# Second output projection as seven block products in two halves of the channels, inside the gated stage's loop

## The chip, the cores and the metric

The kernel runs on one core of one Trainium2 chip. The metric is the device time of one execution in microseconds (us). Times of before are the median of three runs.

## The reference, cut to what matters

A trunk of two layers over x (2048 tokens x 1024 channels), all in float32. The second layer is a gated MLP:

```python
uv, z = p[..., :2 * SG_WIDTH], p[..., 2 * SG_WIDTH:]      # p = h @ w_in_o, SG_WIDTH = 2048
uv = gelu(uv); u, v = uv[..., :SG_WIDTH], uv[..., SG_WIDTH:]
v = layer_norm(v, g_ln, b_ln)
mixed = einsum('gij,bnjgc->bnigc', w_s, v in chunks of 128 tokens) + b_s
g = u * mixed * silu(z)                                    # 2048 tokens x 2048 channels
y = g @ w_out_o                                            # 2048 x 1024
x = x + gate * rms_norm(y, g_post)
```

The change concerns the last two lines for this layer.

## The kernel before

**Matmuls.** Every float32 product is made from operands split in a rounded part ("hi") and a rest ("lo"): hi x hi, hi x lo and lo x hi, so three TensorE instructions of 512 columns for each 128 x 128 x 512 block. ScalarE makes the hi (a Copy), POOL or DVE the lo (a subtraction).

**Stages.** First layer; its output projection (`out_*` with l = 0); the v stage (`v_*`, L2404 to L2568); the gated stage (`uz_*`, L2770 to L3038); the second output projection (`out_*` with l = 1). Each engine runs its own program in order and waits on semaphores.

**The v stage** makes v = gelu(h @ w_v) in four blocks (n) of 512 columns, each of 16 token tiles (p). PE makes a tile in PSUM (24 matmuls), ScalarE's `evac` (L2452) takes it to one of four buffers `vev[p % 4]`, SyncE's `store` (L2420) writes it to DRAM. `evac` of tile p waits until the store of tile p - 4 has landed (L2455), and PE's tile p waits for `evac` of p - 2 (L2535). In the last block SyncE issues, right behind the store of p = 0, the four loads `pair_load` of the first unit's weights (L2440), and from p = 9 on loads of `part_load`. Meanwhile POOL makes `part_sums` (L2643 to L2679): for each half of the tokens and each of four kk, ten (second half: thirteen) sums of 128 x 512 in the buffer `tq`, which go to the scratch `hc` by DMAs that POOL issues itself. `tq` lies where `wpr`, the target of `pair_load`, lies, so `pair_load` waits until these DMAs have landed (L2731).

**The gated stage** is a loop of units: h, a half of the tokens (0, 1), and 16 channel tiles of u and z. A unit is a 2 x 2 block product by Strassen's scheme (Winograd's form): seven products k = 0 to 6 (`product`, L2980), each of 12 matmuls, into banks (2 + u, 4, 5, 6, 5, 6, 2 + u); products 4, 5 and 6 accumulate onto what lies there, after DVE (`zu2`, `zu3`, `zT`, `uT`, L2934 to L2962) has taken the sum before out. After product 3 come 8 matmuls of `mixed` (16 instructions in the trace). In a unit POOL makes for the next unit three sums (L2742 to L2745), a fourth (L2750) and seven lo parts (L2768), each subtraction after ScalarE's hi part, which waits for this unit's product k (L2759), since the operand buffer `wc` is single. SyncE's program of a unit is `pair_load` x4 (each waits for a certain lo part, L2734), `store` of the unit before, and `load_v`. Between h = 0 and h = 1 the 28 operand tiles of the moving side are exchanged: `part_load` (a ring of six buffers, DMA), `part_hi` (ScalarE), `part_lo` (DVE); 12 of them in the last unit of h = 0 ("ending"), 16 in the first unit of h = 1 ("opening").

**The second output projection** loads 16 weight tiles and their split, makes four token tiles together while these come in (L2340 to L2358), then twelve tiles (L2362 to L2380) with 96 matmuls each: 1536 matmuls. Per token tile ScalarE squares (L2254), POOL makes 1/rms (two small operations, L2292 and L2294), DVE scales with the gate (L2319) and adds x (L2323), SyncE stores.

Of the kernel before, what the change touches and what calls it, by code (L numbers as in the profile page):

```python
# [62 lines left out]
def emit(nc, a, out):  # L63
# [12 lines left out]
    hc = scratch("hc", (2, 7, 4, P, 512))  # L76

    with ExitStack() as ctx:
# [1974 lines left out]
        def attn_sp(sp):  # L2053
# [37 lines left out]
            def last_store():  # L2091
# [16 lines left out]
                    wr=at("owr0", X0 + 60 * K, [P, 2, D]), gr=at("ogr0", X0 + 56 * K, [P, 2, 512])),  # L2108
               dict(h=at("ow_h1", H0, [P, CT, D], F32R), lo=at("ow_l1", H0 + 64 * K, [P, CT, D], F32R),
                    f=at("of_1", X0 + 16 * K, [P, 1, CT, P]), fh=at("of_h1", X0 + 32 * K, [P, 2, CT, P], F32R),  # L2110
                    fl=at("of_l1", X0, [P, 2, CT, P], F32R),
                    gh=at("og_h1", X0 + 8 * K, [P, 2, 512], F32R), gl=at("og_l1", X0 + 12 * K, [P, 2, 512], F32R),
                    x=at("oxt1", X0 + 48 * K, [P, 2, D]), y=at("oy1", X0 + 24 * K, [P, 2, D]),
                    wr=at("owr1", X0 + 58 * K, [P, 2, D]), gr=at("ogr1", X0 + 66 * K, [P, 2, 512]))]
# [31 lines left out]
        def out_sp(sp, l, out, between=None, before=None, after=None):  # L2146
# [11 lines left out]
            for k in range(OK[l]):  # L2158
                c = o_c(l, k)
                if k == 2 + 2 * l and before:  # L2160
                    before()
                if l and k == 5:
                    sp.wait_ge(s_pp, E_pp + 7 * NU_)
                    sp.wait_ge(s_zst, E_zst + 16 * NU_)
                    fetch_f(4, 0)
# [4 lines left out]
                if l:  # L2170
                    sp.wait_ge(s_zst, E_zst + 16 * (k + 1))
# [57 lines left out]
        def out_act(act, l, between=None, after=None):  # L2229
            o = O_W[l]  # L2230
            for k in range(OK[l]):
                if l and k < 2:
                    continue
                if l and k == 4:
                    act.wait_ge(s_zmu, E_zmu + 4 * NU_)
                if not l or k > 2:
                    out_act_w(act, l, k)
                out_act_g(act, l, k)
# [35 lines left out]
        def out_pool(pool, l, between=None):  # L2274
            o = O_W[l]
            for k in range(OK[l]):
                c = o_c(l, k)
                pool.wait_ge(s_ofh, o_f(l, O_G) - OK[l] + k + 1)
                if l and k == 0:
                    pool.wait_ge(s_pp, E_pp + 7 * (NU_ - 1) + 2)  # L2280
# [30 lines left out]
        def out_dve(dve, l, between=None, after=None):  # L2311
            o = O_W[l]
            for k in range(3 * l, OK[l]):
                out_dve_w(dve, l, k)
# [21 lines left out]
        def out_pe(pe, l):  # L2336
# [3 lines left out]
            for k in range(OK[l]):  # L2340
# [3 lines left out]
                for t in (0, 2, 3, 1) if l and k == 0 else range(O_G):  # L2344
                    if l == 0 and k == 0 and t == 3:
                        pe.wait_ge(s_oa, MH * NP_ * 2 + (E_oa + 3))
                    if l and k == 0:
                        last_evicted(pe, t)
# [70 lines left out]
        def v_sp(sp):  # L2419
# [151 lines left out]
        NU_ = 2 * CT  # L2571
        H_AT = ((0, 0), (0, 2), (0, 3), (4, 2), (4, 3), (4, 1), (4, 0))
# [22 lines left out]
        s_hse, E_hse = s_mst, 8 * NT  # L2595
        s_hch, E_hch = s_mkf, NT
# [23 lines left out]
        def cnt(j, per, add=0):  # L2620

            h, i, u = j
            return i * (2 * per) + ((CT * h + u) * per + add)

        def unit_loop(eng, pair):
            for h in range(2):
                pair(h, 0)
                with eng.Fori(1, CT // 2 - 1) as i:
                    pair(h, i)
                pair(h, CT // 2 - 1)  # L2630
# [8 lines left out]
        def part_of(m):  # L2639

            return (0, 1 + m // 4, m % 4) if m < 16 else (1, (m - 16) // 4, m % 4)
# [38 lines left out]

        def ring(m):
# [8 lines left out]
        def part_load(sp, m):  # L2690
            half, idx, kk = part_of(m)
# [6 lines left out]
            sp.dma_start(tile[:, :], hc[half, idx, kk]).then_inc(landed, 16)  # L2698

        def part_hi(act, m):  # L2700
            half, idx, kk = part_of(m)
            tile, landed, value, last = ring(m)
            act.wait_ge(landed, value)
            if half:
                act.wait_ge(s_pp, E_pp + 7 * (CT - 1) + idx + 1)
# [4 lines left out]
        def part_lo(dve, m):  # L2710
            half, idx, kk = part_of(m)
# [14 lines left out]
        def pair_load(sp, j, ahead, wait=True):  # L2726
# [3 lines left out]
            if not wait:  # L2730
                sp.wait_ge(s_tqs, E_tqs + 256)  # L2731
# [482 lines left out]
```

## Time and profile before

| | us |
|---|---|
| median of 3 runs (2997.35 to 3000.93) | 2997.48 |
| the profiled execution, its own time | 2995.26 |
| its span in the trace | 2993.5 |
| TensorE busy in it | 2888.2 (96%) |
| mean granted TensorE clock | 0.986 |

The trace lists instructions by engine with start and duration; a matmul's duration overlaps with the next one's, so that what one costs is the distance of two starts. "Idle before" in square brackets names what the engine waited for. SPq is SyncE's queue of DMA requests.

### The profile page before, as it was taken

How to read it: one execution, taken by the hardware profiler on the slowest of the kernel's cores; microseconds unless marked ns; L12 is line 12 of the kernel's file. 1: busy time of each engine (PE TensorE's matmuls, PEld its weight loads, DVE VectorE, ACT ScalarE, POOL GpSimd, SP SyncE). 2: the span in 40 equal slices, each digit the busy share in tenths (PEclk: the TensorE clock that was granted, in tenths of full speed). 3: DMA queues.
4: the chain of work that ended last, by engine and by line, in shares of the span. 5: the costliest groups of instructions: out<-in, count | busy, mean ns of one | idle time of the engine just before them, and what ended most of it. 6: DMA issues, size and time to landing. Idle time of an engine off the chain costs nothing.

```text
span 2993.5 us, 48838 instructions
## 1 busy us (share of the span) xinstructions
PE 2888.2 (96%) x16164; PEld 2403.8 (80%) x16164; DVE 1602.7 (54%) x2733; ACT 1350.0 (45%) x2410; POOL 1162.0 (39%) x1134
## 2 busy tenths in 40 slices
PE   4999999999999999999999999999998999999998
PEld 3768888788788888887887888888886888888887
DVE  6577777765677777774336222255556555532111
ACT  4652254555555555553236111265656656532111
POOL 0211111356333333332330772086765767623221
PEclk8999999999999999999999999999998999999999
DMA  7233355597211111113653332243235332244231
GB/s 266 73 127 103 102 164 163 166 285 208 83 56 57 56 57 56 57 56 100 211 175 123 130 150 88 95 131 101 95 102 179 99 101 95 91 165 158 93 104 56
DMA packets 285737, 357.66 MB, mean 119 GB/s; under 512 B 20196, under 2 KB 190308, under 8 KB 285063
## 3 DMA queue, kind: packets, MB, share of 16 engines
q1 hardware_dynamic: 282536, 344.43, 35.2%
q0 software_dynamic: 3072, 11.54, 0.9%
q8 instruction: 78, 1.28, 0.2%
q14 instruction: 51, 0.42, 0.1%
HBM read 241.99 MB, written 113.90 MB: 119 GB/s over the span
## 4 chain that ended last, share of the span: by engine, by line
PE 82%; issue 5%; DVE 4%; POOL 4%; ACT 3%; DMA 2%; SPq 1%; DVEq 0%; POOLq 0%; ACTq 0%
PE PS L3006 6%; PE PS L3007 6%; PE PS L3008 6%; PE PS L342 4%; PE PS L2372 4%; PE PS L2374 4%; PE PS L2373 4%; PE PS L344 4%; PE PS L343 4%; PE PS L1793 4%; PE PS L1771 4%; PE PS L2540 3%; PE PS L2542 3%; PE PS L2541 3%; PE PS L1794 2%
## 5 line engine op out<-in xcount | busy, mean ns | idle before, releaser
L3006 PE MATMUL PS<-hTh,wc 128*128 128x512 f32 x896 | 354.3, 395 | 15.5 <-issue 13.9
L3007 PE MATMUL PS<-hTl,wc 128*128 128x512 f32 x896 | 350.7, 391 | 0.0
L3008 PE MATMUL PS<-hTh,wc 128*128 128x512 f32 x896 | 350.4, 391 | 0.0
L342 PE MATMUL PS<-hTh,whi 128*128 128x512 f32 x640 | 257.9, 403 | 1.5 <-DVE hTl L296 1.1
L344 PE MATMUL PS<-hTh,wlo 128*128 128x512 f32 x640 | 250.4, 391 | 0.0
L343 PE MATMUL PS<-hTl,whi 128*128 128x512 f32 x640 | 250.1, 391 | 0.0
L2768 POOL TENSOR_TENSOR wc<-wpr,wc 128x512 fp32r<-128x512 f32 x128 | 176.7, 1380 | 179.8 <-ACT wc L2764 179.8
L1874 ACT ACTIVATE pb__164<-PS,nm,rq 128x512 f32<-128x512 f32 x256 | 197.3, 779 | 104.0 <-DVE nm L1937 104.0
L2372 PE MATMUL PS<-ow_h,of_h 128*128 128x512 f32 x576 | 224.4, 390 | 1.5 <-DVE oy L2323 1.4
L2374 PE MATMUL PS<-ow_h,of_l 128*128 128x512 f32 x576 | 224.1, 389 | 0.0
L2373 PE MATMUL PS<-ow_l,of_h 128*128 128x512 f32 x576 | 224.1, 389 | 0.0
L2319 DVE SCALAR_TENSOR_TENSOR oy<-PS,small,gate 128x1024 f32<-128x1024 f32 x32 | 41.1, 1283 | 329.8 <-POOL small L2294 329.7
L3006 PEld LDWEIGHTS PS<-hTh,wc 128*128 128x128 f32 x896 | 169.4, 189 | 52.6 <-issue 17.3
L1881 ACT ACTIVATE pt<-PS 128x512 fp32r<-128x512 f32 x256 | 139.5, 598 | 155.1 <-PE PS L1771 155.1
L2540 PE MATMUL PS<-vsh,hTh 128*128 128x512 f32 x512 | 199.8, 390 | 2.0 <-DVE vsl L2490 1.5
L2542 PE MATMUL PS<-vsh,hTl 128*128 128x512 f32 x512 | 199.2, 389 | 0.0
L2541 PE MATMUL PS<-vsl,hTh 128*128 128x512 f32 x512 | 199.2, 389 | 0.0
L3008 PEld LDWEIGHTS PS<-hTh,wc 128*128 128x128 f32 x896 | 169.3, 189 | 35.4
L3007 PEld LDWEIGHTS PS<-hTl,wc 128*128 128x128 f32 x896 | 169.5, 189 | 34.2 <-issue 0.2
L2039 POOL TENSOR_TENSOR diag<-ident,rinv 128x128 f32<-128x128 f32 x64 | 37.8, 591 | 390.3 <-PE PS L1781 285.5
L1793 PE MATMUL PS<-pt,mvh 128*128 128x512 f32 x512 | 185.4, 401 | 1.1 <-DVE pt L1950 1.1
L2286 POOL TENSOR_TENSOR of_l<-of,of_h 128x1024 fp32r<-128x1024 f32 (+1 forms) x24 | 84.1, 3502 | 240.2 <-ACT of_h L2247 240.2
(305 smaller groups left out, 7127.5 us busy)
## 6 DMA issues: line engine op xcount, KB each, us to landing
wpr<-wuz SPq DMA_DIRECT2D x128, 256.0 KB, 3.3
projT<-pev SPq DMA_DIRECT2D x80, 256.0 KB, 2.7
xt<-x SPq DMA_DIRECT2D x8, 2048.0 KB, 8.3
mw<-wmod SPq DMA_DIRECT2D x64, 256.0 KB, 2.8
oxt<-x SPq DMA_DIRECT2D x32, 512.0 KB, 4.7
sg_v<-vev SPq DMA_DIRECT2D x64, 256.0 KB, 2.4
vm<-sg_v SPq DMA_DIRECT2D x32, 512.0 KB, 3.8
sgT<-mT SPq DMA_DIRECT2D x32, 512.0 KB, 3.5
```

The costliest lines, as they stand in the source:

```text
L342: pe.matmul(PS[:, bank, :], w[1][:, s, k, :], hTh[:, k, b], start=(k == 0), stop=False)
L343: pe.matmul(PS[:, bank, :], w[1][:, s, k, :], hTl[:, k, b], start=False, stop=False)
L344: mm = pe.matmul(PS[:, bank, :], w[2][:, s, k, :], hTh[:, k, b], start=False, stop=(k == KD - 1))
L1793: pe.matmul(PS[:, 6, :], vh[:, tok], pt[:, k, :, :].rearrange("p a q -> p (a q)"), start=(k == 0), stop=False)
L2372: pe.matmul(o, w["fh"][:, u, k, :], w["h"][:, k, c], start=(k == 0), stop=False)
L2373: pe.matmul(o, w["fh"][:, u, k, :], w["lo"][:, k, c], start=False, stop=False)
L2374: mm = pe.matmul(o, w["fl"][:, u, k, :], w["h"][:, k, c], start=False, stop=(k == OK[l] - 1))
L2540: pe.matmul(o, hTh[:, k, tok], vsh[:, k, :], start=(k == 0), stop=False)
L2541: pe.matmul(o, hTh[:, k, tok], vsl[:, k, :], start=False, stop=False)
L3006: pe.matmul(o, wc[:, k, 0, kk, :], hh, start=(kk == 0 and not onto), stop=False, skip_group_check=onto)
L3007: pe.matmul(o, wc[:, k, 0, kk, :], hl, start=False, stop=False, skip_group_check=onto)
L3008: mm = pe.matmul(o, wc[:, k, 1, kk, :], hh, start=False, stop=(kk == 3), skip_group_check=onto)
```

## The change

The second output projection is no longer a stage of its own. The loop of units gets two more passes, h = 2 and h = 3, one for each half (1024) of the 2048 channels, of 8 units with 256 tokens each. A unit is again seven products of 12 matmuls; the moving operand is now the projection's weight in seven block combinations, of which four are made ahead (`out_sums`, POOL, behind `part_sums`, through `tq`), and the stationary one is the gated result, read back from `sgT`. Pass 2 stores its y to the scratch `half_y`; pass 3 loads and adds it, and does squares, 1/rms, scale and residual per token tile s of the pair within the units. The exchange of 28 operand tiles happens three times (into h = 1, 2, 3), with its requests in another order. `pair_load` of the first unit now waits until `out_sums` is through.

In pass 3 the work of a unit j is, beside the products: DVE adds the stored half (`add_p`) behind the sums of products 3, 4 and 5, scales (`scale`, two operations for each token tile s) and adds x1 (`add_x`, two operations); those for tile 0 of the unit before come in the midst of unit j, `scale(before(j), 0)` between `zu2` and `zu3`. ScalarE does `squares` (two operations for a tile), POOL `rstd` (three small operations for a tile). All of `scale`, `add_x` and `add_p` (but for one) have two operands in SBUF. Product 4 waits for `zu3` as before.

The core of the diff, by function:

```diff
@@ v_sp
             for p in range(NT):
                 store(NV - 1, p)
                 if p == 0:
-                    pair_load(sp, (0, 0, 0), 0, False)
+                    pair_load(sp, (0, 0, 0), range(4), True)
@@ unit_loop
+        PAIRS = (CT // 2, CT // 2, NT // 4, NT // 4)
+            for h in range(4):
+                unit((h, 0, 0))
+                unit((h, 0, 1))
+                with eng.Fori(1, PAIRS[h] - 1) as i:
+                    unit((h, i, 0))
+                    unit((h, i, 1))
+                unit((h, PAIRS[h] - 1, 0))
+                unit((h, PAIRS[h] - 1, 1))
@@ out_sums
+        def out_sums(pool):
+
+            b11, b12, b21, b22 = (tq[:, j, :] for j in range(4))
+            for n in range(8):
+                q, kk = divmod(n, 4)
+
+                def sum_(m, dst, x, y, ready):
+                    pool.wait_ge(*ready)
+                    pool.tensor_tensor(dst, x, y, ALU.subtract).then_inc(s_tw, 1)
+                pool.wait_ge(s_tqs, E_tqs + 256 + 48 * n)
+                for m in range(2):
+                    pool.dma_start(tq[:, 2 * m:2 * m + 2, :], a["woo"][8 * q + kk + 4 * m].rearrange("p (j c) -> p j c", j=2)
+                                   ).then_inc(s_tqs, 16)
+                sum_(1, b11, b12, b11, (s_tqs, E_tqs + 256 + 48 * n + 32))
+                sum_(2, b12, b22, b12, (s_tw, E_tw + 4 * n + 1))
+                sum_(3, b22, b22, b11, (s_tw, E_tw + 4 * n + 2))
+                sum_(4, b21, b21, b22, (s_tw, E_tw + 4 * n + 3))
+                pool.wait_ge(s_tw, E_tw + 4 * n + 4)
+                pool.dma_start(hw[q, kk], tq[:, :, :]).then_inc(s_tqs, 16)
@@ pair_load
+        def pair_load(sp, j, ns, first=False):
+
+            if first:
+                sp.wait_ge(s_tqs, E_tqs + 256 + 48 * 8)
...
@@ uz_sp, unit
+                parts(ending, 0, 6)
+                if not is_last(j):
+                    pair_load(sp, after(j), (0, 1))
+                if h > 1 and before(j)[0] == 2:
+                    store_y(before(j), 1)
+                if h == 3:
+                    load_p(j, 1)
+                parts(opening, 12, 18)
+                if not is_last(j):
+                    pair_load(sp, after(j), (2, 3))
+                parts(opening, 18, 22)
+                if not first and before(j)[0] < 2:
                     store(before(j))
+                elif h > 1:
...
+                parts(ending, 6, 12)
+                parts(opening, 22, 28)
+                if not is_last(j) and after(j)[0] < 2:
+                    load_v(after(j))
@@ uz_pool
             part_sums(pool)
+            out_sums(pool)
...
+                for k in range(7):
+                    if not is_last(j):
                         pair_lo(pool, j, 1, k)
                         if k == 1:
                             pair_last(pool, j, 1)
+                    if k == 0 and j[0] == 3 and before(j)[0] == 3:
+                        rstd(before(j), 0)
+                    if k == 4 and j[0] == 3:
+                        rstd(j, 1)
@@ uz_act, unit
+                parts(opening, 12)
+                if h == 3 and before(j)[0] == 3:
+                    squares(before(j), 0)
...
                 hi(4)
+                if h == 3:
+                    squares(j, 1)
@@ uz_dve, unit
                 dve.tensor_tensor(zu2[:, :], PS[:, 4, :], zu2[:, :], ALU.add).then_inc(s_zu, 1)
+                parts(ending, 0)
+                if h == 3 and before(j)[0] == 3:
+                    scale(before(j), 0)
                 dve.wait_ge(s_zu, E_zu + cnt(j, 2, 1))
                 dve.wait_ge(s_pp, E_pp + cnt(j, 7, 3))
                 dve.tensor_tensor(zu3[:, :], PS[:, 5, :], zu2[:, :], ALU.add).then_inc(s_zu, 1)
+                if h == 3 and before(j)[0] == 3:
+                    add_x(before(j), 0)
+                parts(opening, 16)
...
                 dve.tensor_tensor(zT[1][:, :], PS[:, 6, :], zu3[:, :], ALU.add).then_inc(s_zc22, 1)
+                if h == 3:
+                    add_p(j, 1, 1)
...
+                if h == 3:
+                    add_p(j, 0, 1)
+                    scale(j, 1)
...
+                        dve.tensor_tensor(uT[0][:, :], PS[:, 2 + u, :], yp[:, 0, 0:512], ALU.add).then_inc(s_c11, 1)
+                        add_x(j, 1)
@@ the engines' programs
-            out_sp(sp, 1, out, before=last_store)
-            out_pool(pool, 1)
-            out_act(act, 1)
-            out_dve(dve, 1)
-            out_pe(pe, 1)
```

## Rows read from the trace of the kernel before

**Rows 1.** The page: busy time, share of the span and instructions of each engine
```profile
PE 2888.2 (96%) x16164; PEld 2403.8 (80%) x16164; DVE 1602.7 (54%) x2733; ACT 1350.0 (45%) x2410; POOL 1162.0 (39%) x1134
```
**Rows 2.** Timeline of PE: start us, duration us; two distant matmuls, then the projection's ends
```profile
1549.92 0.39 PE L2372 MATMUL PS<-ow_h,of_h 128*128 128x512 f32 x1
...
1568.28 0.39 PE L2372 MATMUL PS<-ow_h,of_h 128*128 128x512 f32 x1
...
2636.18 0.39 PE L2352 MATMUL PS<-ow_h,og_h 128*128 128x512 f32 x1
...
2985.39 0.39 PE L2374 MATMUL PS<-ow_h,of_l 128*128 128x512 f32 x1
```
**Rows 3.** Timeline of POOL in the v stage: store of one kk, next sum; end
```profile
1657.03 1.00 POOL L2671 DMA_DIRECT2D hc<-tq  x1 [0.31 <-POOL tq L2656]
1661.73 1.28 POOL L2656 TENSOR_TENSOR tq<-hTh 128x512 f32<-128x512 f32 x1 [3.70 <-DMA hc<-tq]
...
1819.55 0.71 POOL L2679 DMA_DIRECT2D hc<-tq  x1
1869.27 1.29 POOL L2742 TENSOR_TENSOR wsx<-wpr 128x512 f32<-128x512 f32 x1 [49.01 <-DMA wpr<-wuz]
```
**Rows 4.** DMA issues, 1450 to 2994 us: KB each, median us from issue to landing
```profile
hc<-tq POOLq DMA_DIRECT2D x4, 512.0 KB, 3.2
sg_v<-vev SPq DMA_DIRECT2D x64, 256.0 KB, 2.4
```
**Rows 5.** Timeline of SyncE's queue, last block of the v stage
```profile
1864.43 1.87 SPq L2736 DMA_DIRECT2D wpr<-wuz  x4
```
**Rows 6.** Timeline of ScalarE, same block: the evacuation of tile 6
```profile
1896.06 0.60 ACT L2456 ACTIVATE vev<-PS 128x512 f32<-128x512 f32 x1 [4.84 <-PE PS L2542]
```
**Rows 7.** Timeline of PE: `mixed` ahead of the exchange, its pauses, `mixed` behind it
```profile
2273.12 1.95 PE L3025 MATMUL PS<-sw,vm 128*128 128x128 f32 x16
...
2301.41 0.77 PE L3006 MATMUL PS<-hTh,wc 128*128 128x512 f32 x1 [9.72 <-issue]
...
2315.29 0.77 PE L3006 MATMUL PS<-hTh,wc 128*128 128x512 f32 x1 [3.99 <-issue]
...
2334.46 1.95 PE L3025 MATMUL PS<-sw,vm 128*128 128x128 f32 x16
```
**Rows 8.** Timeline of PE: two pauses elsewhere, and the matmuls behind the first
```profile
1391.78 0.76 PE L2352 MATMUL PS<-ow_h,og_h 128*128 128x512 f32 x1 [2.54 <-issue]
1392.34 0.63 PE L2353 MATMUL PS<-ow_l,og_h 128*128 128x512 f32 x1
1392.77 0.63 PE L2354 MATMUL PS<-ow_h,og_l 128*128 128x512 f32 x1
...
1573.82 0.44 PE L309 MATMUL PS<-ident,xt 128*128 128x128 f32 x2 [2.94 <-DVE oy L2323]
```
**Rows 9.** Timelines of DVE and POOL, second unit: neither waits
```profile
1975.21 1.67 DVE L2972 TENSOR_TENSOR mT<-mT,zT 128x512 f32<-128x512 f32 x1
...
1974.53 1.80 POOL L2768 TENSOR_TENSOR wc<-wpr,wc 128x512 fp32r<-128x512 f32 x1
1976.30 1.74 POOL L2768 TENSOR_TENSOR wc<-wsx,wc 128x512 fp32r<-128x512 f32 x1
```
**Rows 10.** Timelines of DVE and POOL in a steady unit of h = 1
```profile
2519.50 0.69 DVE L2939 TENSOR_TENSOR zu<-PS,zu 128x512 f32<-128x512 f32 x1 [2.03 <-PE PS L3008]
...
2518.49 1.30 POOL L2768 TENSOR_TENSOR wc<-wpr,wc 128x512 fp32r<-128x512 f32 x1
```
**Rows 11.** Timeline of all engines, the tail
```profile
2985.82 1.02 ACT L2254 ACTIVATE oy<-PS 128x1024 f32<-128x1024 f32 x1 [20.64 <-PE PS L2374]
2987.01 0.19 POOL L2292 TENSOR_TENSOR small<-small 128x1 f32<-128x1 f32 x1 [20.94 <-ACT oy L2254]
2987.28 0.55 POOL L2294 TENSOR_TENSOR small<-small,negh 128x1 f32<-128x1 f32 x1
2990.43 0.34 SPq L2184 DMA_DIRECT2D out<-oy  x1
```

More of the change, by code:

```diff
@@ L2312, in out_dve @@
             o = O_W[l]
[L2313 removed]
+            for k in range(OK[l]):
                 out_dve_w(dve, l, k)
@@ L2796, in unit, with parts @@
             def unit(j):
-                first, last = is_unit(j, 0, 0, 0), is_unit(j, 1, CT // 2 - 1, 1)
-                ending, opening = is_unit(j, 0, CT // 2 - 1, 1), is_unit(j, 1, 0, 0)
-                def parts(on, *ms):
+                h = j[0]
+                ending, opening, m0 = is_ending(j), is_opening(j), m_first(j)
+                first = is_unit(j, 0, 0, 0)
+                def parts(on, lo, hi):
                     if on:
-                        for m in ms:
+                        for m in range(m0 + lo, m0 + hi):
@@ L2803, in parts @@
                             part_load(sp, m)
-                parts(ending, *range(16, 22))
-                if not last:
-                    pair_load(sp, j, 1)
-                if not first:
-                    store(before(j))
-                parts(ending, *range(22, 28))
-                parts(opening, *range(28, 38))
-                if not last:
-                    load_v(j, 1)
-                parts(opening, *range(38, 44))
-            def pair(h, i):
-                for u in range(2):
-                    unit((h, i, u))
+                parts(ending, 0, 6)
@@ L2906, in unit, with add_p @@
                 hi(6)
-            def pair(h, i):
-                for u in range(2):
-                    unit((h, i, u))
-            unit_loop(act, pair)
+            unit_loop(act, unit)
+            squares((3, PAIRS[3] - 1, 1), 0)
         def uz_dve(dve):
+            def add_p(j, s, b):
+                y = (uT, zT)[s][b]
+                dve.wait_ge(s_py[s], E_py + cnt_y(j, 16, 16))
+                if s:
+                    dve.wait_ge((s_zc21, s_zc22)[b], (E_zc21, E_zc22)[b] + cnt(j, 1, 1))
+                else:
+                    dve.wait_ge(s_zc12, E_zc12 + cnt(j, 1, 1))
+                dve.tensor_tensor(y[:, :], y[:, :], yp[:, s, b * 512:(b + 1) * 512], ALU.add).then_inc(s_pa[s], 1)
@@ L2920, in parts @@
                     if on:
-                        for m in range(first, first + 4):
+                        for m in range(m0 + lo, m0 + lo + 4):
                             part_lo(dve, m)
@@ L2979, in uz_pe @@
+            unit_loop(dve, unit)
+            scale((3, PAIRS[3] - 1, 1), 0)
+            add_x((3, PAIRS[3] - 1, 1), 0)
         def uz_pe(pe):
```

402 lines of the change are left out of this document (236 added, 166 removed).

## The prediction

> **What bounds the kernel now.** The page's first part shows TensorE busy for 96% of the span and every other engine below 55% [rows 1]: a change pays where it takes matmuls away, and costs where it makes PE wait. The timeline of PE gives the price of a matmul: two starts 81 instructions apart lie 18.36 us apart, so 0.2267 us each; the duration of 0.39 is overlap. The same view shows the second projection from 2636.18 to 2985.62, 349.4 us for 1536 matmuls (348.2 at that price), so nothing waits there [rows 2]. Next I read who is free where the added work goes: POOL in the v stage, what SyncE's queue holds behind its loads, and how the one exchange of operand tiles goes today. The reader should see three things: POOL ends `part_sums` only at 1819.55 [rows 3]; SyncE issues the first unit's loads at 1864.43, in the midst of the stores of the v stage [rows 5]; and the exchange pauses PE twice [rows 7].
>
> **1. Fewer matmuls: -44.7.** 16 units x 7 x 12 = 1344 matmuls x 0.2267 = 304.7 us in place of 349.4. The `mixed` matmuls stay with h = 0 and 1.
>
> **2. `out_sums` and the wait of the first `pair_load`: +52.5.** The step that I think decides. POOL's program puts `out_sums` behind `part_sums`, whose last DMA is issued at 1819.55; with its landing of 3.2 us [rows 4] `out_sums` starts at 1822.8. One of its eight iterations is a chain in one buffer: two loads of 512 KB, four dependent sums, a store of 1 MB, each waited for. The store: the last sum ends 0.31 before 1657.03, the next use of `tq` is at 1661.73, 5.0 us [rows 3]; I take 4.9. The sums: 1.28 each and some 0.08 for the semaphore between dependent ones, 5.4. The loads: nothing shows a load from POOL's queue. Nearest from below is POOL's store of 512 KB, 3.2 us to landing, with 0.7 for issuing the other ahead of it: 3.9; from above SyncE's four loads of together 1 MB, from the first issue at 1864.43 to the sum that needs them at 1869.27, 4.8 [rows 3, 5]. I take 4.5, as 1 MB has to come here as well. An iteration is 14.8 us, eight are 118.4, and `out_sums` ends at 1941.2.
>
> SyncE waits for that end at tile 0 of the last v block, and behind the wait stand the stores of tiles 1 to 15. Tile 5's evacuation needs the store of tile 1, and PE's tile 7 needs that evacuation. So PE makes tiles up to 6, whose evacuation starts at 1896.06 [rows 6], and stops there. From 1941.2: four loads issued in 1.87 [rows 5], the store's 2.4 to landing [rows 4], the evacuation's 0.6: tile 7 starts at 1946.1, 50.1 us late. Nothing covers this: PE is the bound and has no other work in its program. A resource with slack, POOL, is used (it is idle for 49 us from 1820 [rows 3]), but the work is longer than its slack. The matmuls behind a pause can run at half rate: behind one of 2.54 us they start 0.43 apart in place of 0.23, the clock's level of 1.2 GHz in place of 2.4 [rows 8]. I count 12 such matmuls, 2.4 us. Ends: iterations of 13.8 and 16.5 us give +44 and +66.
>
> The Trainium skill's page DMA: Bandwidth & Descriptors (section Anatomy of one DMA, SWDGE path) puts a DMA of this queue at some 2.0 us and its bytes over 436 GB/s. For 512 KB that is 3.2, as the stores show; an estimate from it with 0.7 for the issue is 3.9 a pair of loads, an iteration of 14.2, and this part 5 us smaller.
>
> **3. Three exchanges for one: +6.** Today's exchange pauses PE for 9.72 and 3.99 us [rows 7], with matmuls at the slow level behind each. Its whole cost: from `mixed` to `mixed` two units last 61.34 us; a steady unit is 84 x 0.2267 + 1.79 (1.95 less the overlap of 0.16) = 20.84, so it costs 19.7. In it the tiles for product 3 are requested behind all of `pair_load` and `store`. In the new order they are requested ahead, and ScalarE and DVE take them first. What then is late next: DVE's lo parts of products 3 to 6 and the ring of six buffers, each refilled only when its lo part is made. Walking the unit with 0.63 a hi, 0.7 to 1.1 a lo and 3.7 a landing I get about 10 us with the clock for h = 1, 10 for h = 2 (the ending unit's `Silu`, `Gelu` and products are late in both), and 4 for h = 3, where ScalarE has little to do. Sum 25 against 19.7: +6; ends -4 and +16.
>
> **4. The units of pass 3: +25.** In pass 2 DVE and POOL have less to do than today: no loss. In pass 3 a unit lasts 12 x 7 x 0.2267 = 19.05 us. With T its start, product 2 ends at T + 8.2 and product 4 is to start at T + 10.9, for which `zu3` must be out. Ahead of `zu3` DVE now has `scale(before, 0)`, which waits for `rstd`, which stands on POOL behind the lo part of product 0. In a steady unit DVE starts `zu3` at 2519.50, which is T + 8.2, so T is 2511.3, and that lo part starts at 2518.49 = T + 7.2 and ends at T + 8.5 [rows 10]. In pass 3 ScalarE frees product 6 some 0.5 earlier (no `Gelu` ahead of it), but two `add_x` and a `scale` fall into POOL's sums. Where neither waits for data, two such instructions take turns: POOL's goes from 1.28 to some 1.75, DVE's from 0.69 to 1.67 [rows 9]. So the lo part ends between T + 8.0 and T + 8.9; `rstd` adds 0.27 + 0.27 + 0.55 = 1.1 [rows 11]; two `scale` are 1.4 undisturbed and 3.4 where POOL's next lo part is there first, which it is, as its operand is ready; `zu3` 0.7 and a start 0.1. Product 4 starts between T + 11.3 and T + 14.2, 0.4 to 3.3 late; I take 3.0, near the upper end, because both `scale` meet a ready POOL. `zT[1]`, which product 5 needs, then stands behind two `add_x` and adds up to 0.7; I take 0.4. Six units have this (the first has no unit before it, in the last POOL has no lo parts): 6 x 3.4 = 20. Pauses of this length: the one of 2.54 us had slow matmuls behind it, one of 2.94 us none, its next instruction lasting no longer than usual [rows 8]. At eight slow matmuls, 1.6 us, for half of the pauses: 5. Ends 2 and 32.
>
> The Trainium skill's page SBUF — State Buffer (section Who interferes with whom) says that an operation of VectorE with two SBUF inputs and a GpSimd one that reads SBUF exclude each other for the whole instruction. The trace agrees (1.67 for 0.69) [rows 9]; were it only a shared rate, part 4 would be near its low end, which is the second rival below.
>
> **5. The tail: +2.** From the last matmul (2985.6) to the end are 7.9 us today, with squares of 1.2, `rstd` 0.8, scale and add 2.5 and a store of 3.1 [rows 11]. In the new one a sum from PSUM (0.7) comes ahead, squares are two of 0.8, `rstd` has one operation more.
>
> **Sum.** 2995.3 - 44.7 + 52.5 + 6 + 25 + 2 = 3036. The rows come from an execution of 2995.26 us (span 2993.5); the median of the runs is 2.2 higher, within what I leave in the range. A change of this kernel under 0.2% (6 us) can't be told from none.
>
> **Rivals.**
> - *Forecast, both waits (0.57):* 3036, with 3018 to 3056 from the ends of its terms.
> - *The v stage waits, pass 3 does not (0.16).* For it: DVE is idle for 46% of the span and POOL for 61% [rows 1]. Against: the order on DVE puts `scale` ahead of `zu3`. 3036 - 25 = 3011.
> - *Faster: SyncE's wait is over in time (0.08).* Its place is the wait in the first `pair_load`. It costs nothing if `out_sums` ends by about 1890.7 (4.9 us, as above, before tile 7 is due at 1896.0, and half a us for safety), that is if an iteration takes under 8.5 us. Against it: sums and store alone are 10.3 [rows 3]. 3036 - 52.5 = 2984, and 2959 if pass 3 is smooth as well.
> - *More waits (0.16):* iterations of 16.5 (+14), half rate behind every pause (+5), exchanges at their upper end (+10): 3065.
> - *It all but cancels (0.03):* short loads and a smooth loop, near 3000.
>
> **Range.** 3004 to 3062: it leaves out the faster case and a part of the heavy one. Faster 0.08, same 0.04, slower 0.88.
>
> **What the new profile would show.** If part 2 is right: a pause of PE of about 50 us from 1896 in the last v block, SyncE's queue waiting for a POOL DMA, and eight iterations of 14 to 16 us on POOL. If part 4 is right: pass 3 units 22 to 23 us apart, those of pass 2 19.05, and product 4's first matmul waiting for DVE's `zu3`. Part 3: three exchanges of 4 to 10 us each. Part 1: 192 matmuls fewer. I am wrong if PE has no pause near 1896, or if units of pass 2 are longer than 19.1 us.

## The result and the profile after

The changed kernel is slower: 3067.51 us (median of 4 runs, 3062.66 to 3073.37) against 2999.2 for the kernel before on the same chip (4 runs, 2997.35 to 3001.03), a ratio of 1.0226 with an interval of 1.0213 to 1.0239. I had forecast 3036, with a range to 3062. The profiled execution of after took 3062.66, its span is 3060.9, 67.4 above the span of before.

The page of after, busy time by engine, answers to [rows 1]:

```profile
PE 2863.9 (94%) x15972; PEld 2379.2 (78%) x15972; DVE 1776.0 (58%) x2925; ACT 1411.4 (46%) x2582; POOL 1391.0 (45%) x1354
```

192 matmul instructions are gone (44.7 us less), but the busy time of PE fell by 24 us only, since more of it runs at the low clock: the mean granted clock is 0.971, and was 0.986. What PE waits for (waits view; us in total, times, longest):

```profile
PE PS L2521 <- ACT vev L2437: 58.3, 1, 58.3
...
PE PS L3184 <- DVE zu L3099: 22.0, 9, 3.4
PE PS L3184 <- issue: 18.6, 6, 8.1
```

One pause of 58 us, and small ones behind it. They lie in three places.

**The v stage**, whose rows answer to [rows 3, 5, 6]. Timeline of POOL, the first, second and last iteration of `out_sums`, and the first sum for the gated stage:

```profile
1824.78 1.15 POOL L2728 DMA_DIRECT2D tq<-woo  x2 [3.47 <-DMA hc<-tq]
1830.42 5.36 POOL L2725 TENSOR_TENSOR tq<-tq 128x512 f32<-128x512 f32 x4 [4.49 <-DMA tq<-woo]
1836.07 0.56 POOL L2735 DMA_DIRECT2D hw<-tq  x1 [0.30 <-POOL tq L2725]
1840.49 1.07 POOL L2728 DMA_DIRECT2D tq<-woo  x2 [3.85 <-DMA hw<-tq]
...
1937.23 5.28 POOL L2725 TENSOR_TENSOR tq<-tq 128x512 f32<-128x512 f32 x4 [4.08 <-DMA tq<-woo]
1942.80 0.56 POOL L2735 DMA_DIRECT2D hw<-tq  x1 [0.30 <-POOL tq L2725]
1953.47 1.25 POOL L2803 TENSOR_TENSOR wsx<-wpr 128x512 f32<-128x512 f32 x1 [10.11 <-DMA wpr<-wuz]
```

Each step waits for the one before. From 1824.78 to the landing of the last store are 122.1 us, 15.3 an iteration. SyncE's queue over the same stretch:

```profile
1865.02 0.34 SPq L2404 DMA_DIRECT2D sg_v<-vev  x1
1946.91 1.78 SPq L2798 DMA_DIRECT2D wpr<-wuz  x4
1949.04 7.24 SPq L2404 DMA_DIRECT2D sg_v<-vev  x6
```

Between tile 0's store and the first load the queue stands still for 82 us; six stores are ready behind it. ScalarE and PE wait in turn, and PE's next matmuls are slow:

```profile
1954.68 1.25 ACT L2437 ACTIVATE vev<-PS 128x512 f32<-128x512 f32 x2 [67.92 <-DMA sg_v<-vev]
```

```profile
1955.33 0.80 PE L2521 MATMUL PS<-vsh,hTh 128*128 128x512 f32 x1 [58.32 <-ACT vev L2437]
1955.92 0.63 PE L2522 MATMUL PS<-vsl,hTh 128*128 128x512 f32 x1
```

The first product of the gated stage begins at 2006.98; before it began at 1945.52. That is **+61.5**: the pause and the slow matmuls behind it. 1.0 of it lies ahead of the v stage, which itself begins at 1586.09 and began at 1585.13; in the v stage are 60.5.

**The exchanges.** ScalarE takes the first sum of each unit out of PSUM (`zu<-PS`), so the distance of these starts is a unit's length. Around the exchange into h = 2, then into h = 3:

```profile
2669.97 0.60 ACT L3007 ACTIVATE zu<-PS 128x512 f32<-128x512 f32 x1 [1.60 <-PE PS L3186]
2697.98 0.58 ACT L3007 ACTIVATE zu<-PS 128x512 f32<-128x512 f32 x1
2724.84 0.60 ACT L3007 ACTIVATE zu<-PS 128x512 f32<-128x512 f32 x1 [2.09 <-PE PS L3186]
...
2839.08 0.60 ACT L3007 ACTIVATE zu<-PS 128x512 f32<-128x512 f32 x1 [2.09 <-PE PS L3186]
2863.55 0.58 ACT L3007 ACTIVATE zu<-PS 128x512 f32<-128x512 f32 x1
2890.50 0.60 ACT L3007 ACTIVATE zu<-PS 128x512 f32<-128x512 f32 x1 [0.40 <-PE PS L3186]
```

Into h = 2: 54.87 for a unit with `mixed` and one without, which steady take 20.84 + 19.04 = 39.88; so it costs 15.0. Into h = 3: 51.42 less twice 19.04 is 13.3. Into h = 1, as in [rows 7], from the start of `mixed` at 2333.68 to the next at 2386.17, 52.49 less 41.68 is 10.8. Together 39.1, in place of 19.7 for the one exchange of before: **+19.4**. During them DVE's lo parts take twice as long, and ScalarE waits for the ring (timelines of DVE and ScalarE):

```profile
2866.10 5.90 DVE L2768 TENSOR_TENSOR hTl<-hst,hTh 128x512 fp32r<-128x512 f32 x4
```

```profile
2875.82 1.27 ACT L2763 ACTIVATE hTh<-hst 128x512 fp32r<-128x512 f32 x2 [4.89 <-DMA hst<-woo]
```

**Pass 2** runs at 18.96 to 19.12 a unit, with nothing to wait for. **Pass 3** does not. One unit of it, on POOL, DVE and PE:

```profile
2966.95 1.30 POOL L2829 TENSOR_TENSOR wc<-wpr,wc 128x512 fp32r<-128x512 f32 x1
...
2968.75 0.55 POOL L2952 TENSOR_TENSOR small<-small,negh 128x1 f32<-128x1 f32 x1
2969.26 1.27 POOL L2829 TENSOR_TENSOR wc<-wsx,wc 128x512 fp32r<-128x512 f32 x1
```

```profile
2969.33 3.42 DVE L3055 SCALAR_TENSOR_TENSOR uT<-uT,small,gate 128x512 f32<-128x512 f32 x2 [2.89 <-POOL small L2952]
2972.68 0.68 DVE L3099 TENSOR_TENSOR zu<-PS,zu 128x512 f32<-128x512 f32 x1
```

```profile
2973.41 0.80 PE L3184 MATMUL PS<-hTh,wc 128*128 128x512 f32 x1 [3.29 <-DVE zu L3099]
2974.00 0.63 PE L3185 MATMUL PS<-hTl,wc 128*128 128x512 f32 x1
...
2976.13 0.57 PE L3184 MATMUL PS<-hTh,wc 128*128 128x512 f32 x1
```

The reader should see the chain from left to right: lo part of product 0 to 2968.2, `rstd` to 2969.3, then POOL's next lo part starts 0.07 ahead of DVE's `scale` and the two engines take turns; `zu3` only at 2972.68; PE starts product 4 at 2973.41, 3.29 late, at 0.43 a matmul for the first few. Six units have such a pause, 18.7 us in all. The units follow each other at 23.9 to 25.5, most of them at 24.2. From the start of the second unit at 2887.7 to the end of the last matmul at 3051.7 are seven units and 164.0 us; 7 x 19.05 is 133.35: **+30.7**. The tail, 9.2 for 7.9, gives **+1.3**. With the matmuls' -44.7 the sum is 61.5 + 19.4 + 30.7 + 1.3 - 44.7 = +68.2 for a span that grew by 67.4; the first two units of h = 0 took 0.9 less than before.

### The profile page after: what moved, and what is told of

Same layout as the page of the kernel before. It is cut to its first block, busy times and chain, and to the rows that moved or that the text cites. A ratio compares the mean times of both kernels' runs of the same rounds, so it can differ in the third digit from the quotient of the medians.

```text
span 3060.9 us, 49850 instructions
## 1 busy us (share of the span) xinstructions
PE 2863.9 (94%) x15972; PEld 2379.2 (78%) x15972; DVE 1776.0 (58%) x2925; ACT 1411.4 (46%) x2582; POOL 1391.0 (45%) x1354
## 4 chain that ended last, share of the span: by engine, by line
PE 69%; POOL 10%; DMA 7%; issue 6%; DVE 4%; ACT 3%; SPq 1%; DVEq 0%; POOLq 0%; ACTq 0%
PE PS L3184 9%; PE PS L3186 8%; PE PS L3185 8%; PE PS L344 4%; PE PS L346 4%; PE PS L345 4%; POOL tq L2692 4%; PE PS L1795 4%; PE PS L1773 4%; PE PS L1796 2%; PE PS L1763 2%; PE PS L1764 2%; PE PS L1762 2%; PE PS L1766 2%; PE PS L1765 2%
## 5 line engine op out<-in xcount | busy, mean ns | idle before, releaser
L3184 PE MATMUL PS<-hTh,wc 128*128 128x512 f32 x1344 | 535.8, 399 | 47.5 <-DVE zu L3099 22.0
L3185 PE MATMUL PS<-hTl,wc 128*128 128x512 f32 x1344 | 530.0, 394 | 0.0
L3186 PE MATMUL PS<-hTh,wc 128*128 128x512 f32 x1344 | 529.7, 394 | 0.0
L2829 POOL TENSOR_TENSOR wc<-wpr,wc 128x512 fp32r<-128x512 f32 x192 | 268.0, 1396 | 206.4 <-ACT wc L2825 206.4
L3184 PEld LDWEIGHTS PS<-hTh,wc 128*128 128x128 f32 x1344 | 256.8, 191 | 108.5 <-issue 33.8
L3186 PEld LDWEIGHTS PS<-hTh,wc 128*128 128x128 f32 x1344 | 256.4, 191 | 54.3
L3185 PEld LDWEIGHTS PS<-hTl,wc 128*128 128x128 f32 x1344 | 257.1, 191 | 52.7 <-issue 0.2
L2521 PE MATMUL PS<-vsh,hTh 128*128 128x512 f32 x512 | 200.7, 392 | 60.3 <-ACT vev L2437 58.3
L2829 POOL TENSOR_TENSOR wc<-wsx,wc 128x512 fp32r<-128x512 f32 x144 | 193.3, 1343 | 107.7 <-ACT wc L2825 107.7
L2477 DVE BATCH_NORM_STATS2 vst<-vev 128x6 f32<-128x512 f32 (+1 forms) x64 | 44.3, 693 | 293.7 <-ACT vev L2437 293.7
L334 POOL TENSOR_TENSOR whi<-wraw,zero 128x1024 fp32r<-128x1024 f32 x18 | 35.0, 1945 | 361.9 <-PE PS L346 361.9
L2437 ACT ACTIVATE vev<-PS 128x512 f32<-128x512 f32 x64 | 38.2, 596 | 303.6 <-PE PS L2523 235.7
L2825 ACT ACTIVATE wc<-wpr 128x512 fp32r<-128x512 f32 x192 | 119.8, 624 | 123.8 <-PE PS L3186 121.9
```

What stands on the lines that cost most here:

```text
L2521: pe.matmul(o, hTh[:, k, tok], vsh[:, k, :], start=(k == 0), stop=False)
L2829: pool.tensor_tensor(w_part(k, 1), W_SRC[k], w_part(k, 0).bitcast(F32), ALU.subtract).then_inc(s_wcl, 1)
L3184: pe.matmul(o, wc[:, k, 0, kk, :], hh, start=(kk == 0 and not onto), stop=False, skip_group_check=onto)
L3185: pe.matmul(o, wc[:, k, 0, kk, :], hl, start=False, stop=False, skip_group_check=onto)
L3186: mm = pe.matmul(o, wc[:, k, 1, kk, :], hh, start=False, stop=(kk == 3), skip_group_check=onto)
```

## The experiments

Each is the changed kernel with the edit shown. It stands against 3062.66, the changed kernel's profiled execution (spans: against 3060.9). All but the last two experiments are single runs. The changed kernel's own four runs lie 10.7 apart, and 3062.66 is the lowest of them; and though no edit changes anything ahead of the v stage, it begins in the traces anywhere between 1581.5 and 1591.0. So a total alone shows nothing below some 10 us, and the readings rest on places in the trace. The kernel before, run beside them, gave 3000.8 with experiments 1, 3, 6 and 7, 2995.2 with 4, 5 and the first two kernels of 8, and 2998.11 (median of 13) with 2, 9, 10 and the third kernel of 8.

### 1. Without the sums

```diff
-            out_sums(pool)
-                sp.wait_ge(s_tqs, E_tqs + 256 + 48 * 8)
+                sp.wait_ge(s_tqs, E_tqs + 256)
-                return hw[h - 2, kk, :, (3, 1, 0, 2)[idx - 1], :]
+                return a["woo"][8 * (h - 2) + kk, :, 0:512]
```

> out_sums is left out: the four block combinations of the projection's weight are replaced by the raw blocks (that part of the computation is missing), so nothing is waited for. Theory: the first unit starts at 1945.5 as in the kernel before instead of 2007.0, total 3063 - 61.5 = 3001 us; the exchanges and pass 3 as in the changed kernel (39 and 31 us over their matmuls). Rival (out_sums costs something in the units too, through its scratch): exchanges change by over 3 us.

3001.2, the theory's number. From the start of the v stage (1587.64) to the first product (1948.10) are 360.5 us, as in the kernel before (360.4); the changed kernel takes 420.9. So the sums are the cause of the 60.5 us in the v stage. They were not all of the difference: the exchange into h = 2, read as above, costs 11.6 here for 15.0, which by the measure set (over 3 us) is the rival's side; the other two changed by 1.2 at most. Why this one is cheaper stays open: in experiment 2, whose pass 2 has its sums, it costs 14.8.

### 2. Half of the sums

```diff
-            for n in range(8):
+            for n in range(4):
-                sp.wait_ge(s_tqs, E_tqs + 256 + 48 * 8)
+                sp.wait_ge(s_tqs, E_tqs + 256 + 48 * 4)
+            if h == 3 and idx in (1, 2, 3, 4):
+                return a["woo"][8 + kk, :, 0:512]
```

> out_sums makes only its first four iterations (the sums for h = 2); pass 3 takes raw blocks of the weight in place of its four sums, so the sums for h = 3 are left out. SyncE's wait stays behind tile 0. Theory (the work costs nothing as long as it ends by about 1890.7, and one for one behind that): four iterations of 15.3 end at 1886, the pause of 58 us is wholly gone, 3000 to 3005, as without any sums. Rival (the traffic of the sums, or the store that lands behind the loads, costs something even when nothing is late): 3010 and up.

3001.84, the theory's number: half of the work is free. POOL issues the fourth store in time, and its first sum for the gated stage comes 60 us earlier than above:

```profile
1882.49 0.56 POOL L2737 DMA_DIRECT2D hw<-tq  x1 [0.30 <-POOL tq L2727]
1893.36 1.28 POOL L2805 TENSOR_TENSOR wsx<-wpr 128x512 f32<-128x512 f32 x1 [10.31 <-DMA wpr<-wuz]
```

So the first half of `out_sums`, some 61 us, costs nothing, and the other 61 cost 60.5. The point from which it decides is, by the whole chain, 1946.9 less the pause of 58.3, or 1888.6; the prediction had 1890.7.

### 3. The loads behind all stores

```diff
-                if p == 0:
-                    pair_load(sp, (0, 0, 0), range(4), True)
                 for m in part_slots(p):
                     part_load(sp, m)
+            pair_load(sp, (0, 0, 0), range(4), True)
```

with ScalarE's first two hi parts behind the last evacuation.

> The first unit's four operand loads stand behind all stores of the v stage, and ScalarE's first two hi parts behind the last evacuation; everything else as in the changed kernel. Theory (SyncE's wait for out_sums holds the stores, and only that stops PE): the pause of 58.3 us at tile 7 is gone; instead product 0 of the first unit waits for its operands, some 15 us (loads at 1950, 4.8 us to land, three sums 3.9, hi and lo 2), total about 3063 - 45 = 3018 us. Rival (POOL's DMA traffic or its work itself slows the v stage): the pause stays within 10 us of 58, total over 3050.

3025.91, 8 more than expected. The pause of 58 us is gone; three others are there (timeline of PE):

```profile
1928.18 0.72 PE L2517 MATMUL PS<-vsh,hTh 128*128 128x512 f32 x1 [3.04 <-ACT vev L2436]
1943.33 0.50 PE L2517 MATMUL PS<-vsh,hTh 128*128 128x512 f32 x1 [2.38 <-ACT vev L2436]
1968.28 0.80 PE L3180 MATMUL PS<-hTh,wc 128*128 128x512 f32 x1 [19.22 <-POOL wc L2825]
```

The last is the price of loads that come late. Ahead of each of the two first ScalarE waits for an operand tile's landing, and the kernel without the sums has no pause there. The slowing goes both ways: from 1910 on, when the loads of operand tiles begin, two of POOL's pairs of loads take 7.6 and 7.3 us to land both, in place of 5.1 to 5.7, and one of its stores is landed 7.0 after its issue in place of 4.4.

### 4. The loads behind tile 11

The same, with `if p == 11:` in place of `if p == 0:`.

> The first unit's four loads stand behind the store of tile 11 of the last v block in place of tile 0, and ScalarE's first two hi parts behind the last evacuation. No evacuation waits for the stores of tiles 12 to 15, so SyncE's wait for out_sums (through at 1942.8) should hold up nothing of the v stage. Theory (of the 61.5 us only the tail from the landing of the loads to the first lo part stays): loads from 1943.2, landed about 1949.5, two sums, hi and lo to 1955.5; first product at 1955 to 1957 in place of 2007, time 3013 to 3016. Rival (POOL's DMAs slow the v block itself, or the loads land later still, as with the loads behind all stores, where the first product began at 1968.3): 3022 or more.

3041.55: wrong, and the rival's side. PE waits 23.79 us. The cause stands in the queue of SyncE and on ScalarE:

```profile
1955.27 1.76 SPq L2795 DMA_DIRECT2D wpr<-wuz  x4
1957.08 1.38 SPq L2750 DMA_DIRECT2D hst<-hc  x3
```

```profile
1961.62 1.90 ACT L2760 ACTIVATE hTh<-hst 128x512 fp32r<-128x512 f32 x3 [28.73 <-DMA hst<-hc]
1963.43 0.58 ACT L2437 ACTIVATE vev<-PS 128x512 f32<-128x512 f32 x1
```

I had looked only at the stores behind the waiting loads. Behind them stood also three `part_load`, and ScalarE has their `part_hi` ahead of tile 12's evacuation. A wait was moved, and it met another customer of the same queue. The chain itself also ran longer: it ended at 1955.3, 129.4 after its start in place of 122.1, and most of that was lost in the two iterations that lay beside loads of operand tiles. One of them (timeline of POOL; 6.6 for the store, 7.0 for the loads):

```profile
1916.15 0.56 POOL L2732 DMA_DIRECT2D hw<-tq  x1 [0.30 <-POOL tq L2722]
1922.75 1.07 POOL L2725 DMA_DIRECT2D tq<-woo  x2 [6.04 <-DMA hw<-tq]
1929.78 5.99 POOL L2722 TENSOR_TENSOR tq<-tq 128x512 f32<-128x512 f32 x4 [5.96 <-DMA tq<-woo]
```

### 5. The sums' store in two halves

```diff
                 sum_(3, b22, b22, b11, (s_tw, E_tw + 4 * n + 2))
+                pool.dma_start(hw[q, kk, :, 0:2, :], tq[:, 0:2, :]).then_inc(s_tqs, 16)
                 sum_(4, b21, b21, b22, (s_tw, E_tw + 4 * n + 3))
                 pool.wait_ge(s_tw, E_tw + 4 * n + 4)
-                pool.dma_start(hw[q, kk], tq[:, :, :]).then_inc(s_tqs, 16)
+                pool.dma_start(hw[q, kk, :, 2:4, :], tq[:, 2:4, :]).then_inc(s_tqs, 16)
```

The counts of the semaphore are raised to match.

> out_sums stores each result in two halves of 512 KB, the first as soon as the second of the four sums is made, so that it lies beside two sums and the next first load can start sooner; nothing else is changed, SyncE's wait stays behind tile 0's store. Theory (the wait of 58.3 us follows the length of the chain one for one): an iteration goes from 15.3 to 12.5 us, the chain ends 22 us earlier, the pause of PE is about 36 us, time 3043 to 3047. Rival (the bytes or the queue set the chain, not its dependencies): iterations of over 14.5 us, time above 3058.

3061.0. An iteration lasts 14.0 to 15.8 us, not 12.5; PE's pause is 52.66 in place of 58.32. My expectation was worked out wrongly: the next loads still wait for the second half, which takes 3.2 us to land where the whole took 4.4, and issuing the first half between the sums costs 0.6, so some 0.6 us an iteration is won. The pause follows the chain as the theory says: the last store has landed at 1942.1 for 1946.9, 4.8 us earlier, and the evacuation comes 5.0 behind the issue of its store in place of 5.6. The rival's number came out for a reason that was neither of the two; of the time won in the v stage 3.7 us were lost again behind it, where the edit changes nothing.

### 6. `scale` behind `zu3`

`scale(before(j), 0)` is taken from its place between `zu2` and `zu3` and put ahead of `add_x(before(j), 0)`.

> scale(before, 0) of pass 3 moved on DVE from before zu3 to behind it; the rest as in the changed kernel. Theory (the place in DVE's order makes PE wait): the six pauses of 2.1 to 3.4 us at product 4 and the slow clock behind them go, pass 3's units fall from 24.2 to about 19.5 us, but zT[1] now stands behind two scale and two add_x, up to 6.7 us where POOL is in the way each time: product 5 may wait instead, 1 to 3 us. Total 3063 - 20 = 3043, between 3033 and 3060. Rival (the shared port is the bound, whatever the order: 21.5 us of its time in a unit): units stay at 21.5 us or more, total over 3045.

3064.65, the rival. `zu3` comes at once, and `zT` (L3108 here) is late in its place (DVE, then PE):

```profile
2971.95 3.46 DVE L3055 SCALAR_TENSOR_TENSOR uT<-uT,small,gate 128x512 f32<-128x512 f32 x2 [0.20 <-POOL small L2952]
2975.34 3.45 DVE L3063 TENSOR_TENSOR uT<-uT,yx 128x512 f32<-128x512 f32 x2
2978.70 0.68 DVE L3108 TENSOR_TENSOR zT<-PS,zu 128x512 f32<-128x512 f32 x1
```

```profile
2979.44 0.50 PE L3183 MATMUL PS<-hTh,wc 128*128 128x512 f32 x1 [2.98 <-DVE zT L3108]
```

Four operations with two SBUF operands take 6.9 us in turns with POOL and do not fit between two products (2.72 us each) in either of the two places. The order is not the cause; the length is.

### 7. The gate read from PSUM

PSUM's banks 0 and 1 are free after pass 1. One copy puts the gate there, and `scale` waits for it and reads it from there.

```diff
+                if is_unit(j, 2, 0, 1):
+                    dve.tensor_copy(PS[:, 0:2, :].rearrange("p b f -> p (b f)"), gate[:, 1, :]).then_inc(s_zr, 1)
-                    dve.scalar_tensor_tensor(y[:, :], y[:, :], ors[:, s:s + 1], gate[:, 1, b * 512:(b + 1) * 512], ALU.mult, ALU.mult
+                    dve.scalar_tensor_tensor(y[:, :], y[:, :], ors[:, s:s + 1], PS[:, b, :], ALU.mult, ALU.mult
```

> scale reads the gate from two PSUM banks that pass 3 leaves free (one copy made in pass 2), so it has one SBUF operand and needs no turn with POOL; order unchanged. Theory (taking turns makes scale 3.4 us for two): two scale take 1.4, the pause at product 4 falls from 3.3 to about 1.3 us, mostly without slow clock behind it; units about 20.5, total 3063 - 22 = 3041. Rival (scale's length has another reason, such as the semaphore): scale stays at 3.4 and nothing moves.

3040.63, the theory's number. 20.2 of the 22.1 us lie between the second unit of pass 3 and the last matmul. DVE's row, and PE's:

```profile
2937.20 1.41 DVE L3056 SCALAR_TENSOR_TENSOR uT<-uT,small,PS 128x512 f32<-128x512 f32 x2 [4.02 <-POOL small L2952]
2938.53 0.68 DVE L3102 TENSOR_TENSOR zu<-PS,zu 128x512 f32<-128x512 f32 x1
```

```profile
2939.27 0.50 PE L3187 MATMUL PS<-hTh,wc 128*128 128x512 f32 x1 [1.37 <-DVE zu L3102]
```

Two `scale` take 1.41 in place of 3.42, the largest pause in pass 3 is 1.37, and a unit takes about 20.9 in place of 24.2. The changed kernel rules out that PSUM is the faster source by itself: in its last unit POOL makes no lo parts, and the same `scale`, with both operands in SBUF, takes 1.41 as well (timeline of DVE):

```profile
3039.13 1.41 DVE L3055 SCALAR_TENSOR_TENSOR uT<-uT,small,gate 128x512 f32<-128x512 f32 x2
```

What is left of the lateness has two candidates, neither tried: DVE still waits 4.02 us for `rstd`, and `add_x`, with two operands in SBUF, still takes 2.9 for two.

### 8. What the exchanges consist of

Three kernels change only the exchanges into h = 2 and 3: one leaves the loads of operand tiles out (`if m >= 44: return` in `part_load`, no wait for the landing), one makes DVE's lo parts 1 column wide, one does both.

> Leaves out the DMA loads of the 28 operand tiles exchanged into h = 2 and again into h = 3 (ScalarE splits whatever lies in the ring, without waiting for a landing); hi and lo parts are still made. In the changed kernel these two exchanges cost 15.1 and 13.4 us above steady units. Theory (the lo parts on DVE, which take turns with POOL's and start late behind Silu and Gelu, set the pauses): the two exchanges keep at least 11 each, time 3058 to 3063. Rival (the ring of six and the landings set them): they fall below 8 each, time 3045 to 3053.

> Leaves out nearly all of the work of DVE's lo parts in the exchanges into h = 2 and 3: they are made 1 column wide in place of 512; loads, hi parts and all waits stay. Theory (DVE's lo parts and their turns with POOL set the pauses): the two exchanges fall from 15.1 and 13.4 us to 8 or less each, time 3048 to 3054. Rival (landings and the ring): they keep at least 11 each, time 3058 to 3064; both terms at once would give some 10 each, 3056.

> Leaves out both the loads and nearly all of DVE's lo parts (1 column) in the exchanges into h = 2 and 3; of the exchange only ScalarE's 28 hi parts, each behind its product, are left. With the lo parts out these two exchanges cost 8.6 and 9.4 us, with the loads out 13.0 and 14.6. Theory (with no lo part to wait for, what remains is the ring's landings): they fall below 4 each, 3043 to 3050. Rival (what remains is ScalarE's hi parts themselves, which stand behind the products that free their places and ahead of the unit's own hi parts): 7 or more each, 3053 to 3058.

| | into h = 2 | into h = 3 | time |
|---|---|---|---|
| the changed kernel | 15.0 | 13.3 | 3062.66 |
| without the loads | 12.9 | 14.6 | 3066.4 |
| without the lo parts | 8.6 | 9.4 | 3057.01 |
| without both | 0.4 | 3.1 | 3042.82 |

Each cost is read as above. The last row's, in the kernel without both (ScalarE): 2716.51 less 2676.19 is 40.32, less 39.88 is 0.4.

```profile
2676.19 0.60 ACT L3011 ACTIVATE zu<-PS 128x512 f32<-128x512 f32 x1 [1.60 <-PE PS L3190]
2697.41 0.58 ACT L3011 ACTIVATE zu<-PS 128x512 f32<-128x512 f32 x1
2716.51 0.60 ACT L3011 ACTIVATE zu<-PS 128x512 f32<-128x512 f32 x1 [2.09 <-PE PS L3190]
```

The three kernels' totals also carry a v stage that begins 3.3 us later than in the changed one, so I go by the first two columns. The loads alone give nothing (the theory's side), the lo parts 10 of 28 us, both together 25 (again the theory's side). So there are two chains side by side. The longer is DVE's lo parts; with them gone the landings and the ring take over, at 18.0 in place of 28.3. For the kernel without the lo parts neither the theory nor the rival came true, but what the expectation named last, both at once (some 10 each, 3056). The hi parts on ScalarE alone cost 3.5 for both exchanges.

### 9. Two buffers for the sums

```diff
+        tq2 = at("tq2", X0 + 8 * K, [P, 4, 512])
...
+            def buf(n):
+                return tq2 if n in (2, 4, 6) else tq
...
+                if 1 < n < 7:
+                    stored(n)
+                    load(n + 1)
                 sum_(3, b22, b22, b11, (s_tw, E_tw + 4 * n + 2))
...
-                if p == 0:
-                    pair_load(sp, (0, 0, 0), range(4), True)
-                for m in part_slots(p):
+                for m in (range(3) if p == 8 else part_slots(p) if p > 9 else ()):
                     part_load(sp, m)
+                if p == 8:
+                    pair_load(sp, (0, 0, 0), range(4), True)
```

The loads count on a semaphore of their own, and the two first hi parts move behind tile 12's evacuation. `tq2` lies where the raw weights of the v stage lay, so the loads of n = 2 wait until these are done with.

> out_sums with a second buffer (the place of the raw weights of the v stage, free from 1859.3): iterations 0 and 1 as they are, the six others alternate, and the loads of an iteration are issued in the midst of the sums of the one before. The first unit's loads stand behind tile 8's store (the three first operand tiles ahead of them), the first two hi parts behind tile 12's evacuation. Theory (a wait of SyncE costs only what is late of it: with tile 8 the cover lasts until 1890.7 + 8 x 5.45 = 1934.3): 7.7 us for each of the six iterations, the chain ends near 1915 and the pause is gone, up to 3 us of small ones stay: 3002 to 3009, within 0.3% of the kernel before. Rival (POOL's DMAs in pairs slow each other or the v block, iterations of 10 us and more, or the operand tiles' loads come late as with the loads behind tile 11): a pause of 8 us or more, 3014 and up.

3013.72 (median of 4 runs), a ratio to the kernel before of 1.0049 (1.0032 to 1.0066): 54 us better than the changed kernel's median, 5 above the top of the expectation and just below where the rival's range began, without the rival's pause of 8 us. The pause is gone, with 1.79, 0.70, 0.54 and 0.82 left of it. From the start of the v stage to the first product are 365.2 us, for 420.9 in the changed kernel and 360.4 before it: 55.7 of 60.5 are won. An iteration lasts mostly 8.9 to 9.7 us, not 7.7: POOL's own instructions come to 7.0, the rest is small waits (timeline of POOL):

```profile
1877.49 0.56 POOL L2749 DMA_DIRECT2D hw<-tq  x1 [0.30 <-POOL tq L2740]
...
1882.39 1.09 POOL L2727 DMA_DIRECT2D tq<-woo  x2 [0.69 <-DMA hw<-tq]
...
1886.46 0.56 POOL L2749 DMA_DIRECT2D hw<-tq  x1 [0.30 <-POOL tq L2740]
```

### 10. Both together

Experiments 7 and 9 in one kernel.

> The two changes that worked together: out_sums with two buffers and the pair loads behind tile 8's store, and the gate read from PSUM in scale. Theory (the wait in the v stage and DVE's place in pass 3 are separate terms and add): 61.5 and 24 to 27 less than the changed kernel, 2976 to 2984, so 0.5 to 0.7% faster than the kernel before. Rival (the two overlap, or the two-buffer chain keeps a pause of 8 us or more): 2990 and up, no gain over the kernel before.

2991.4 (median of 8 runs, 2988.16 to 3002.15), a ratio to the kernel before of 0.9982 (0.9969 to 0.9995). It is 76 us better than the changed kernel, where 85 to 88 were expected, and 0.18% below the kernel before: under what the prediction called no different from none. By its number this is the rival's side (2990 and up), but not by the rival's reasons. The two edits do add: together they take 73.2 off the span (2987.7 against 3060.9), alone 49.3 and 22.1, and no pause of 8 us is left in the v stage. It is the two buffers that give less than 61.5.

## Why the prediction missed

The direction was right and the size was not: +68 for a forecast of +39, and a median 5.5 us above the end of the range. Three terms were too small together, which is nearest to the rival "more waits" (0.16, 3065), though not in its parts: iterations were 15.3 and not 16.5, and the exchanges went beyond their upper end. The range was too narrow for the terms' own ends: all at the top they add up to 3066, all at the bottom to 2994. By the steps:

1. **Fewer matmuls, -44.7.** The count is that of the page, 192 less; each costs 0.2267 where PE doesn't wait, as pass 2's 19.04 a unit shows.
2. **`out_sums`, +52.5: measured +61.5.** The chain, the place of the pause, who waits for whom and the point from which it decides were as told (experiments 1 and 2). Mis-sized were the pieces. PE resumed at 1955.33 for a forecast of 1946.1: `out_sums` began 2.0 later, half of it from ahead of the v stage; an iteration was 15.3 for 14.8 (the pair of loads 5.1 to 5.7 for 4.5; sums as forecast; the store 4.7 for 4.9), together 3.7; and the v stage's store, issued behind 1 MB of loads, took 5.6 to the evacuation for 2.4, which is 3.2 more. I had taken the median of a store by itself for one with four loads ahead of it.
3. **Exchanges, +6: measured +19.4.** The step that failed most, beyond its own upper end of +16. The first, into h = 1, came at 10.8 for 10, and the two others at 15.0 and 13.3 for 10 and 4. I counted DVE's lo part at 0.7 to 1.1; beside POOL's it took 1.4 to 1.5 (5.90 for four), though [rows 9] showed 1.67 for such an operation and I used just that in step 4. And "ScalarE has little to do in h = 3" was no reason for 4 us: ScalarE's parts cost 3.5 for both exchanges even alone, and the lo parts and the ring set the pause (experiment 8). The sum had a slip too: 10, 10 and 4 are 24 and not 25, so +4 over 19.7.
4. **Pass 3, +25: measured +30.7.** The walk was right to some tenths: product 4 is 3.3 late for 3.0, DVE's two `scale` last 3.42 for 3.4. The first of the six is only 2.1 late, and `zT` was not late as well, so that the pauses sum to 18.7 for 20. The rest is the clock: I gave half of the pauses 1.6 us of half rate, 5 in all, and all six had slow matmuls close behind them, 6 to 14 each, 12 us in all (PE is busy for 145.5 us there, where its matmuls at full rate come to 133.4). So units came 24.2 apart for the 22 to 23 I had named. The last row of [rows 8], one pause of 2.94 with nothing slow behind it, was read rightly (the granted clock from 1570 to 1590 is 1.00), but it was a single case and stands among transposes of 128 columns; in the trace of experiment 1 the clock did fall in that place (granted clock 0.50 from 1576 to 1582).
5. **Tail, +2: measured +1.3.**

The Trainium skill's page DMA: Bandwidth & Descriptors (Anatomy of one DMA, SWDGE path) gives 2.0 us and the bytes over 436 GB/s. For the 1 MB store that is 4.4, and the trace agrees: issued at 1836.07, landed at 1840.49. For the loads of 512 KB it is 3.2 each; the trace disagrees, with 5.1 to 5.7 from the first issue to the landing of both, though the second is issued 0.5 behind the first, and the estimate made from it, 5 us less for this part, would have been further off. The Trainium skill's page SBUF — State Buffer (Who interferes with whom) names an exclusive turn between a VectorE operation with two SBUF inputs and a GpSimd one that reads SBUF. Experiment 7 agrees: with one input taken from PSUM the same operation goes from 3.42 to 1.41 a pair, in the same place, and with both in SBUF it takes 1.41 too where POOL has nothing to do.

## What to carry to other kernels

- How much work an engine can take for nothing is told neither by its share on the profile's page (POOL idle for 61%) nor by its idle time in that place (49 us): 61 us were free, since PE needed the last landing only by 1888.6, and the 61 behind them cost 60.5. Work out when the last step must have landed, count the chain with every landing in it, and cut it to that length.
- Before a wait is put into a queue, or moved, list everything behind it up to the end of its cover, and for each item who needs it; one kind overlooked (the operand tiles of experiment 4) left a pause of 24 us.
- If two engines take turns, as DVE and POOL here, count every operation with two SBUF operands at the price beside the other engine, everywhere; moving such an operation to another place moved the pause, and moving one operand to PSUM cut it from 3.3 us to 0.5 to 1.4.

## What was not expected of the hardware

- Short pauses within full-rate matmuls of 512 columns were followed by matmuls at 1.2 GHz (0.43 apart for 0.23, granted clock 0.50). In the v stage and the gated stage of the fourteen traces this holds for all 61 pauses of 2.9 to 3.7 us, with 6 to 14 such matmuls; of 26 pauses of 1.8 to 2.7 us nine had none. In pass 3 of the changed kernel the slow rows cost 1.4 to 1.7 us behind a pause, once 2.9. The pauses of 0.4 to 1.4 in experiment 7 had none.
- A store of 256 KB issued behind 1 MB of loads was usable 5.6 us after its issue, in place of 2.4; eight stores beside the traffic of `out_sums` took 3.0 (median).
- With operand tiles' loads beside POOL's 1 MB stores, a v block that had no wait got pauses of PE of 2 to 3 us (5.4 in experiment 3, 2.1 in experiment 4), and POOL's own DMAs took up to 2.6 us longer at the same time. The kernel without the sums has no such pause. That the traffic is the cause is argued from this coincidence; it was not tried by itself.
